# Attention sweep: the low part of q against the high part of k on 64 rows, two heads in two row halves of TensorE

**Profiler page.** The page is one execution under the profiler, slowest core; times in us unless marked ns, Lnnn a source line. Parts: engine busy times, 40 slices in busy tenths (PEclk is TensorE's granted clock), DMA queues, the critical chain, the costliest instruction groups (busy, mean ns, idle before and its releaser), DMA issues. The chain is left out here.

```text
span 3124.1 us, 50304 instructions
## 1 busy us (share of the span) xinstructions
PE 2920.4 (93%) x19104; PEld 2466.8 (79%) x19104; DVE 1910.0 (61%) x2017; ACT 1258.4 (40%) x2073; POOL 648.1 (21%) x397
## 2 busy tenths in 40 slices
PE   7899999997999999996888859999999999799998
PEld 6687888886778888886888848878878888678887
DVE  4655544447555535345878948878877887754433
ACT  5233333332333324330221127777767777521111
POOL 2422222225222222223456600000000000000000
PEclk9899999999999999998999979999999999899999
DMA  7345533333345533336332263542253331152221
GB/s 305 122 127 160 173 122 99 102 108 125 118 148 175 163 95 108 89 91 217 123 129 101 82 157 88 136 125 67 82 137 88 88 97 42 68 182 87 100 81 40
DMA packets 260100, 370.73 MB, mean 119 GB/s; under 512 B 12448, under 2 KB 192928, under 8 KB 242976
## 3 DMA queue, kind: packets, MB, share of 16 engines
q1 hardware_dynamic: 259392, 367.07, 38.1%
q10 hardware_dynamic: 480, 0.53, 0.1%
HBM read 245.92 MB, written 121.64 MB: 118 GB/s over the span
## 5 line engine op out<-in xcount | busy, mean ns | idle before, releaser
L569 PE MATMUL b_ps<-hc_hi,w 128*128 128x512 f32 x3584 | 931.3, 396 | 34.6 <-issue 15.1
L569 PEld LDWEIGHTS b_ps<-hc_hi,w 128*128 128x128 f32 x3584 | 667.7, 189 | 175.2 <-issue 23.2
L1396 DVE TENSOR_TENSOR_SCAN run<-akeep 128x768 f32<-128x768 f32 (+7 forms) x256 | 413.6, 1658 | 130.3 <-ACT akeep L1366 128.3
L569 PE MATMUL b_ps<-hc_lo,w 128*128 128x512 f32 x1792 | 485.7, 393 | 0.0
L689 DVE TENSOR_TENSOR u<-b_ps,u 128x512 f32<-128x512 f32 x320 | 220.5, 689 | 393.7 <-PE b_ps L569 393.3
L569 PEld LDWEIGHTS b_ps<-hc_lo,w 128*128 128x128 f32 x1792 | 339.8, 190 | 73.6
L1355 ACT ACTIVATE wt<-t_ps 128x512 f32<-128x512 f32 (+3 forms) x640 | 313.6, 535 | 142.6 <-PE t_ps L1285 142.4
L1366 ACT ACTIVATE akeep<-z_ps 128x1024 f32<-128x1024 f32 (+7 forms) x384 | 289.8, 779 | 74.7 <-PE z_ps L1274 68.3
L1285 PE MATMUL t_ps<-ident,run 128*128 128x128 f32 x2176 | 310.8, 277 | 6.8 <-DVE run L1396 6.0
L1305 PE MATMUL o_ps<-wt,ad 128*64 128x128 f32 x4352 | 280.0, 277 | 3.8 <-issue 3.8
L1269 PE MATMUL z_ps<-ak,aq 128*128 128x512 f32 (+3 forms) x640 | 250.9, 392 | 33.7 <-DMA aq<-s_qlo 33.3
(11 more groups left out here) (156 smaller groups left out, 3648.2 us busy)
## 6 DMA issues: line engine op xcount, KB each, us to landing
w_raw<-in_w_in SPq DMA_DIRECT2D x64, 1024.0 KB, 5.9
aq<-s_qhi SPq DMA_DIRECT2D x64, 256.0 KB, 6.0
aq<-s_qlo SPq DMA_DIRECT2D x64, 256.0 KB, 6.5
o<-s_o SPq DMA_DIRECT2D x16, 1024.0 KB, 5.3
h_raw<-in_w_ada SPq DMA_DIRECT2D x8, 1024.0 KB, 7.7
xg<-in_x SPq DMA_DIRECT2D x4, 2048.0 KB, 15.8
s_gq<-u SPq DMA_DIRECT2D x32, 256.0 KB, 4.7
s_gf<-u SPq DMA_DIRECT2D x32, 256.0 KB, 3.6
```

The source lines that it names most:

```text
L569: mm = nc.tensor.matmul(bank[:, :], wt[:, n % 2, j, k * P:(k + 1) * P], ht[:, j, k * 512:(k + 1) * 512], start=(j < 4 and c == 0), stop=(c ...
L1396: nc.vector.tensor_tensor_scan(run[:, e, qb % 2, at0:at0 + width][:, ::-1], keepf[:, e, n % 2, 0:width][:, ::-1], keepf[:, e, n % 2, 0:width],
```

**Starting point.**

| | before |
|---|---|
| time, median of 3 runs | 3124.61 us (3121.03 to 3127.47) |
| the profiled execution: its time, its span | 3125.87 us, 3124.1 us |
| sweep, 2200 to 2300 us: PE, PEld, DVE, ACT busy | 99.19, 82.75, 80.98, 72.19 us |
| sweep, 1890 to 2710 us: DVE waits for ACT `akeep` | 152.6 us |
| sweep, 1890 to 2710 us: ACT waits for PE `t_ps` before evicting | 136.0 us |
| sweep, 1890 to 2710 us: PE `t_ps` waits for DVE `run` | 6.0 us |
| TensorE's granted clock in the sweep, 2200 to 2300 us | 1.00 |

**Computes.**

```python
for nb in range(seq // QBLOCK):                      # 16 blocks of 128 queries, 16 heads of 64
    t0, t1 = nb * QBLOCK, (nb + 1) * QBLOCK
    z = jnp.einsum('bhtd,bhsd->bhts', qh[:, :, t0:t1], kh[:, :, :t1]) * scale
    log_keep = jnp.where(mask, jax.nn.log_sigmoid(-z), 0.0)
    rc = lax.cumsum(log_keep, axis=3, reverse=True)
    ...
    w = jnp.where(mask, jnp.exp(jax.nn.log_sigmoid(z) + after), 0.0)
    outs.append(jnp.einsum('bhts,bhsd->bhtd', w, vh[:, :, :t1]))
```

**Change tried.** The high part of k of the second head is put on rows 64 to 127 and its low part on rows 0 to 63. For pieces of 512 columns and more, the low part of q is multiplied with the high part of k alone, over 64 rows: head 0 on the upper row half of the array, head 1 on the lower, after the high-part matmuls of both heads, chunk by chunk in turn. The product of the two low parts is left out in these pieces. Both heads' scores are then signalled at the end. Narrower pieces keep their two full matmuls.

```diff
-                            dst = k[part * SD:(part + 1) * SD, b, e, :].bitcast(F32)
+                            row = (part + e) % 2 * SD
+                            dst = k[row:row + SD, b, e, :].bitcast(F32)
...
-                        nc.tensor.matmul(zz, q_hi, kk, start=True, stop=False)
-                        if diag:
-                            nc.tensor.matmul(z_ps[e][:, a + wd - P:a + wd], unit_b[:, :], never_b[:, :],
-                                             start=False, stop=False, skip_group_check=True)
-                        mm = nc.tensor.matmul(zz, q_lo, kk, start=False, stop=True)
-                    mm.then_inc(z_ready, 1)
+                    halves = width >= 512
+                    for e in range(2):
+                        pe.wait_ge(keep_ready, i * (2 * PP) + (2 * n + e + 1))
+                        for a in range(0, width, 512):
+                            ...
+                            nc.tensor.matmul(zz, q[:, e, 0, toks], kk, start=True, stop=False)
+                            if diag:
+                                ...
+                            if not halves:
+                                mm = nc.tensor.matmul(zz, q[:, e, 1, toks], kk, start=False, stop=True)
+                        if not halves:
+                            mm.then_inc(z_ready, 1)
+                    if halves:
+                        for a in range(0, width, 512):
+                            wd = min(512, width - a)
+                            for e in range(2):
+                                rows = slice(e * SD, (e + 1) * SD)
+                                mm = nc.tensor.matmul(z_ps[e][:, a:a + wd], q[rows, e, 1, toks], k[rows, b, e, lo + a:lo + a + wd],
+                                                      start=False, stop=True)
+                                if a + wd == width:
+                                    mm.then_inc(z_ready, 1)
```

More of the change, by code:

```diff
@@ L1252, in _, with scores @@
                 pe.wait_ge(ones_set, 2)
-                def scores(i, n, e):
+                def scores(i, n):
                     b, qb, lo, width = at(n)
-                    if e == 0 and n % NP == 0:
+                    if n % NP == 0:
                         pe.wait_ge(k_in[b], i * 64 + 64 * (n // PP + 1))
                         pe.wait_ge(q_in[0], i * 256 + 128 * (n // NP + 1))
-                    if e == 0 and n % NP == half_end + 1:
+                    if n % NP == half_end + 1:
@@ L1275, in scores @@
-                    mm.then_inc(z_ready, 1)
+                    toks = slice(qb * P, (qb + 1) * P)
+                    halves = width >= 512
[3 more added lines that the diff above has]
+                            wd = min(512, width - a)
+                            diag = lo + a + wd == (qb + 1) * P
+                            kk = k[:, b, e, lo + a:lo + a + wd]
+                            zz = z_ps[e][:, a:a + wd]
+                            nc.tensor.matmul(zz, q[:, e, 0, toks], kk, start=True, stop=False)
+                            if diag:
+                                nc.tensor.matmul(z_ps[e][:, a + wd - P:a + wd], unit_b[:, :], never_b[:, :],
+                                                 start=False, stop=False, skip_group_check=True)
+                            if not halves:
+                                mm = nc.tensor.matmul(zz, q[:, e, 1, toks], kk, start=False, stop=True)
+                        if not halves:
+                            mm.then_inc(z_ready, 1)
@@ L1321, in step @@
                     if there(n, last):
-                        scores(i, n, 0)
-                        scores(i, n, 1)
+                        scores(i, n)
                     if there(n - LAG_T, last):
```

**Effect.** The edit cost 0.52% of the run time.

The change makes the kernel slower by 0.5%: 3140.07 us (median of 5 runs, 3137.57 to 3142.78) against 3124.61 us of before on the same chip, a ratio of 1.0052 with a 95% interval of 1.0037 to 1.0066.

The account below looks back on a forecast made before the run. TensorE was taken to bound the attention sweep. Row-half switches of 40 us plus waits of 38 us, minus 61 us saved, gave about 16 us more: 3140 us, between 3105 and 3165.

Parts of the forecast that it names:

- the late signal: Attention sweep: both heads' scores come at the end, so ScalarE starts later and keeps TensorE waiting, 35 to 40 us.
- The overlap: Low-part score matmuls in 168 of 192 steps: two row halves streaming at once save half of 122 us, 61 us.
- Entering and leaving: Score steps using row halves: leaving the full array costs 0.10 us, coming back 0.14 us; 168 x 0.24 = 40 us.
- The way to the other side: Score matmuls: row halves don't drain TensorE, 61 us go, some 45 us of waits stay, near 3108 us; faster 0.25.

**Why the prediction was right.**

The prediction was 3140 us, slower, as the sum of three terms: 61 us saved by overlap, 40 us for entering and leaving the row halves, and 38 us of waits because both heads' scores are signalled together. The kernel took 3140.07 us. The main cause was foreseen, but two terms were each off by about 12 us, one too small and one too large, and made up for one another; that the sum came this close is luck.

**The main cause: the late signal.** The forecast was that ScalarE, which used to start on head 0 while TensorE still made head 1's scores, would start at the end of both, and that the next transposes would wait for the evictions queued behind two long sigmoids. That is what made the kernel slower: with the new order alone, all matmuls over 128 rows, it took 3145.36 us, 22.8 us more than before. And with half the sigmoid work left out, the change took 3112.97 us, 27.1 us less, while the kernel before took 3121.68 us with the same omission, a gain of only 0.9 us. The waits are therefore about 26 us: 27.1 by these times, which come from two sets of runs, and 25.2 by the profiled sweeps of the two kernels, added up outside the scores (581.9 less 556.7). The forecast of 35 to 40 us was too much: it had about ten of 24 steps waiting, and the trace has eight that grew by more than 0.2 us. It also took the transposes behind a narrow weighted sum to start as the eviction lets them already before the change. That reading missed a little. In the step it was read from, they began 1.02 us after the weighted sum's start, and in the kernel before with half the sigmoids they did so as well (1.03 us), although the eviction ended 0.43 us sooner. So the 0.14 us read there is the way back from the column halves and no wait, and the transposes had 0.12 us of slack in that step.

**The overlap.** It was assumed, since no row of before showed it, that two heads on two row halves stream at once. They do: the second matmul of a pair starts 3 ns after the first (median, start to start), and four low-part matmuls of a piece of 1024 columns hold TensorE for 0.66 us instead of about 0.96.
**Entering and leaving.** The price was taken from the column halves of the weighted sums, 0.24 us for a round trip, 40 us in all. The switches themselves came near it. They are set here against the kernel with the new order alone, which runs the same order on the full array. Going in, the first low-part matmul starts 0.160 us behind the small mask matmul where it took 0.039 (104 steps), and 0.327 us behind a high-part matmul where it took 0.235 (64 steps). Coming out of a piece wider than 512, the transposes start 0.325 us behind 512 low-part columns where they took 0.232, and 0.04 to 0.09 us later than on the full array behind fewer columns; then they are 0.03 to 0.06 us slower to get going in each of the 168 steps. Added up over the steps, that is an estimate of 41 us. The Trainium skill, "TensorEngine Tiling (Array Packing)", section "Key Properties", says that a change of tiling mode drains the engine. The trace agrees as far as time is lost on both ways.

What the sum left out was a pause inside the visit: in pieces wider than 512 the second pair starts 0.334 us after the first, where full-array matmuls of this size mostly follow each other at 0.235, and in pieces of 512, which have one pair, the transposes start 0.43 us behind it and not 0.325. That is 0.10 us in 168 steps, 17 us. About 8 us of this is not new: with the new order alone, the first low-part matmul behind a mask matmul is followed by the next after 0.314 us on the full array too, in 104 steps. These terms make up 50 us by this estimate, and the net agrees: the scores of the sweep, added up start to start, went from 309.1 to 291.0 us, 18.1 us less, and the transposes behind them took some 9 us more. So TensorE gained 9 us of an estimated 61 and 52 went, 0.31 us a step. The two kernels with half the sigmoids agree in time (3121.68 less 3112.97 is 8.7); their profiled sweeps, one execution of each, differ by 5.5 us.

**The way to the other side**, about 3108 us, needed row halves that cost nothing to enter and leave. With the two halves used head by head, two visits a step and nothing overlapped, the kernel took 3236.46 us, 113.9 us more than before, though the transposes waited only 0.7 us for evictions: the visits are not free, they cost 0.34 us for each of the 336.

**What to carry to other kernels.**

Packing two independent results into one pass of TensorE makes both ready at its end. Where another engine used to start on the first while the second was made, its start moves back by the whole of the second; look at which wait ends last one stage further on, and ask how much slack it had, before counting the TensorE time saved. In this kernel a visit to the row halves cost about 0.31 us (an estimate), against up to 0.47 us saved, so it would want longer runs of matmuls in one mode than one or two pairs at a time; no run here had longer ones.

**What was not expected of the hardware.**

Between two pairs in the row halves TensorE paused by 0.10 us (0.334 us from pair to pair, against 0.235 for most full-array matmuls of 512 columns that follow each other). On the full array the second score matmul behind transposes is as late, 0.32 us after the first instead of 0.235, before the change as well as after it, and so is the second behind a mask matmul, 0.31 us. So it looks like a price of beginning a run rather than one of the row halves; what causes it was not tested.
